# Expert matmuls of a two-layer diffusion block on one core: from split 128-slot products to float32 over four column groups with 96 slots

### What is the reference?

```python
def swiglu(h, w1, w3, w2):
    return (jax.nn.silu(h @ w1) * (h @ w3)) @ w2

def channel_mixer(h, l, ...):
    ...
    logits = (h @ moe_router[i]).astype(jnp.float32)        # h: 256 x 1024
    top_val, top_idx = lax.top_k(logits, TOP_K)             # 2 of 8
    gate = jax.nn.softmax(top_val, axis=-1)
    weight = jnp.einsum('...k,...ke->...e', gate, one_hot(top_idx))
    out = jnp.zeros_like(h)
    for e in range(N_EXPERTS):                              # w1, w3: 1024 x 2816, w2: 2816 x 1024
        out = out + weight[..., e:e + 1] * swiglu(h, moe_w1[i, e], moe_w3[i, e], moe_w2[i, e])
    return out
```

### What was edited?

The experts are no longer split. A plain float32 matmul takes 32 slots as its stationary tile and 256 weight columns as its moving one, and four such matmuls go to four groups of 32 columns of the array (output partitions 0, 32, 64 and 96). Each expert has 96 slots in place of 128, that is three groups of slots; they meet four chunks of the weights' columns, which makes twelve matmuls for every 128 rows of a unit, in three rounds of four. The last block of the up matrices is 192 columns wide. The overflow flag is set above 96 tokens, and then two more passes run. The ring has 14 slots, the first 11 of which are filled from the last projection of the layer on; units of even number are issued by SyncE, of odd number by GpSimd. The scattering product keeps its split.

```diff
-RAW, SPLIT = 6, 4
...
+CAP, GRP = 96, 32
+ROUNDS = 3
+FF_W = (256, 256, 192)
+UNIT_KB = 8
+SLOTS_KB = (48, 56, 64, 72, 80, 88, 96, 108, 116, 163, 171, 0, 8, 16)
+EARLY_SLOTS = 11
+RING = len(SLOTS_KB)
+SEQ = []
+for e_ in range(8):
+    SEQ += [(e_, "up1", 0), (e_, "up3", 0)] + [(e_ - 1, "down", 2)] * (e_ > 0)
+    SEQ += [(e_, "up1", 1), (e_, "up3", 1), (e_, "down", 0), (e_, "up1", 2), (e_, "up3", 2), (e_, "down", 1)]
+SEQ.append((7, "down", 2))
...
+        def part_out(bank, r, w):
+
+            return PS[:, bank + r // 2, r % 2 * BLK:r % 2 * BLK + w]
...
         @block.sync
...
-                def load_unit(e, j):
-                    kind, p, i = ORDER[j]
-                    x = e + 1 if j in NEXT else e
-                    sp.wait_ge(e_lo, place_of(g, e, before(j, RAW_AT)))
-                    src = unit((t["moe_w1"], t["moe_w3"], t["moe_w2"])[kind], x * NB + 2 * p + i)
-                    sp.dma_start(eraw[:, RAW_AT[j], :], src).then_inc(e_in[RAW_AT[j]], 16)
...
+                for e, kind, r in SEQ:
+                    for u in range(units_of(kind, r)):
+                        n = unit_at(g, e, kind, r) + u
+                        if n % 2:
+                            continue
+                        if n >= RING:
+                            sp.wait_ge(e_use, n - RING + 1)
...
+                        sp.dma_start(into, src).then_inc(e_in[n % RING], 16)
...
+            pool.wait_ge(m_lo, 8)
...
+                        if n % 2 == 0:
+                            continue
+                        if n >= RING:
+                            pool.wait_ge(e_use, n - RING + 1)
...
+                        pool.dma_start(into, src).then_inc(e_in[n % RING], 16)
...
         @block.scalar
...
-                def ehi(e, j, n):
-                    end = j == LAST_DOWN and isinstance(e, int) and e == NE - 1
-                    act.wait_ge(e_in[RAW_AT[j]], 16 * n)
-                    act.wait_ge(e_use, place_of(g, e, END_BEFORE if end else before(j, SPLIT_AT)))
-                    A(EH[:, END_SLOT if end else SPLIT_AT[j], :], eraw[:, RAW_AT[j], :], ACT.Copy).then_inc(e_hi, 1)
...
+                    A(sil[:, :, 0:FF_W[r]], up_out(0, FF_W[r]), ACT.Silu).then_inc(e_silu, 1)
...
-            TS(overi[:, 0:1], over[:, 0:1], P + 0.5, None, ALU.is_gt).then_inc(flag_ready, 1)
+            TS(overi[:, 0:1], over[:, 0:1], CAP + 0.5, None, ALU.is_gt).then_inc(flag_ready, 1)
...
-                def elo(e, j):
-                    dve.wait_ge(e_hi, place_of(g, e, j))
-                    s = END_SLOT if j == LAST_DOWN and e == NE - 1 else SPLIT_AT[j]
-                    TT(EL[:, s, :], eraw[:, RAW_AT[j], :], EH[:, s, :].bitcast(F32), ALU.subtract).then_inc(e_lo, 1)
...
+                    TT(mid[:, :, 0:w], sil[:, :, 0:w], up_out(2, w), ALU.mult).then_inc(e_mid, 1)
...
+                def arrived(n):
+                    pe.wait_ge(e_in[n % RING], 16 * (n // RING + 1))
+
+                def up(e, kind, r):
+                    n, m = unit_at(g, e, kind, r), ROUNDS * (NE * g + e) + r
+                    w, bank = FF_W[r], (0, 2)[kind == "up3"]
+                    if m:
+                        pe.wait_ge(e_mid if kind == "up3" else e_silu, m)
...
+                    for u in range(4):
+                        arrived(n + u)
+                        W = ering[(n + u) % RING][:, 0:8 * w].rearrange("p (k c f) -> p k c f", k=2, c=4)
+                        for kk in range(2):
+                            k = 2 * u + kk
+                            for rr in range(ROUNDS):
+                                o = part_out(bank, rr, w)
+                                for q in range(4):
+                                    s, c = (q, rr) if q < 3 else (rr, 3)
+                                    ins = MM(o[GRP * q:GRP * (q + 1), :], G[:, k, e % 2, GRP * s:GRP * (s + 1)], W[:, kk, c, :],
+                                             start=k == 0 and rr % 2 == 0, stop=k == DK - 1, skip_group_check=True)
+                        ins.then_inc(e_use, 1)
...
-                    n, w = (4, 512) if p < UPS - 1 else (8, BLK)
-                    for q in range(n):
-                        k = n * i + q
-                        c = slice(q * w, (q + 1) * w)
-                        MM(o[:, 0:w], G[:, 0, k, half, :], EH[:, s, c], start=k == 0, stop=False)
-                        MM(o[:, 0:w], G[:, 0, k, half, :], EL[:, s, c], start=False, stop=False)
-                        ins = MM(o[:, 0:w], G[:, 1, k, half, :], EH[:, s, c], start=False, stop=k == DK - 1)
-                    ins.then_inc(e_use, 1)
...
+                for e in range(NE):
+                    up(e, "up1", 0)
+                    if e:
+                        turn(e - 1, 2)
+                    up(e, "up3", 0)
+                    if e:
+                        down(e - 1, 2)
+                    else:
+                        scatter_turn()
+                    up(e, "up1", 1)
+                    turn(e, 0)
+                    up(e, "up3", 1)
+                    if e:
+                        scatter(e - 1, (0, 1))
+                    down(e, 0)
+                    if e:
+                        scatter(e - 1, (2, 3))
+                    up(e, "up1", 2)
+                    turn(e, 1)
+                    up(e, "up3", 2)
+                    if e % 2 and e < NE - 1:
+                        gather((e + 1) // 2)
+                    down(e, 1)
...
             with pe.If(pe.value_load(overi[0:1, 0:1], min_val=0, max_val=1) == 1):
                 experts(1)
+                experts(2)
```

More of the change, by code:

```diff
@@ L55, with units_of @@
 SHIFT1, SCALE1, GATE1, SHIFT2, SCALE2, GATE2 = range(6)
-RAW, SPLIT = 6, 4
[L59 to L93, removed]
+CAP, GRP = 96, 32
[10 more added lines that the diff above has]
+SEQ.append((7, "down", 2))
+def units_of(kind, r):
+    return 3 if kind == "down" and r == 2 else 4
+FIRST = {s_: sum(units_of(*q_[1:]) for q_ in SEQ[:i_]) for i_, s_ in enumerate(SEQ)}
+N_EXPERT_UNITS = sum(units_of(*q_[1:]) for q_ in SEQ)
 def unit_bases():
@@ L261, in build, with at @@
[L261 to L265, removed]
+        def at(name, kb, shape, dt=F32):
+            with ExitStack() as here:
+                if kb:
+                    sb(here, "gap_" + name, [P, int(kb * 256)])
+                return sb(here, name, shape, dt)
+        ering = [at(f"expert_units{n}", kb, [P, 2048]) for n, kb in enumerate(SLOTS_KB)]
@@ new lines, in build @@
+        HTH = at("moe_h_tokens_hi", 32, [P, 2, D], R32)
+        HTL = at("moe_h_tokens_lo", 40, [P, 2, D], R32)
+        tri = at("before", 124, [P, P])
+        iot = at("iota", 124.5, [P, ROUNDS * CAP])
+        RTH = at("router_hi", 126, [P, DK, NE], R32)
+        RTL = at("router_lo", 126.25, [P, DK, NE], R32)
+        logits = at("logits", 126.5, [P, 2, NE])
+        tv = at("top_values", 126.5625, [P, 2, 8])
+        ti = at("top_index", 126.625, [P, 2, 8], U32)
+        tif = at("top_index_f", 126.6875, [P, 2, 8])
@@ new lines, in build @@
+        gt = at("top_gates", 126.75, [P, 2, 4])
+        oh = at("one_hot", 126.8125, [P, 2, 4, NE])
+        msk = at("chosen", 127.0625, [P, 2, NE])
+        wex = at("expert_weight", 127.125, [P, 2, NE])
+        over = at("overflow", 127.1875, [P, NE])
+        overi = at("overflow_flag", 127.25, [P, NE], mybir.dt.int32)
+        rank = at("rank", 127.3125, [P, 2, NE])
+        wslot = at("slot_weight", 127.375, [P, NE])
+        mid = at("expert_mid", 127.5, [P, ROUNDS, BLK])
+        midT = at("expert_midT", 130.5, [P, 8, CAP])
@@ new lines, in build @@
+        mo_h = at("moe_h", 133.5, [P, DK, L])
+        selT = at("scatter", 133.5, [P, NE, L], R32)
+        RH = at("moe_h_hi", 141.5, [P, DK, L], R32)
+        RL = at("moe_h_lo", 149.5, [P, DK, L], R32)
+        YO = at("expert_out", 141.5, [P, D])
+        YH = at("expert_out_hi", 145.5, [P, D], R32)
+        YL = at("expert_out_lo", 149.5, [P, D], R32)
+        sil = at("expert_silu", 153.5, [P, ROUNDS, BLK])
+        G = at("gathered", 156.5, [P, DK, 2, CAP])
+        sel = at("select", 24, [P, 2, NE, CAP], R32)
@@ L348, in build, with unit_at, done_at, up_out @@
         items_before = [0, 16, 32, 48, 56]
[L350 to L363, removed]
+        def unit_at(g, e, kind, r):
+            return N_EXPERT_UNITS * g + FIRST[e, kind, r]
+        def done_at(g, e, kind, r):
+            return unit_at(g, e, kind, r) + units_of(kind, r)
+        def up_out(bank, w):
+            return PS[:, bank:bank + 2, :].rearrange("p b (r f) -> p (b r) f", f=BLK)[:, 0:ROUNDS, 0:w]
+        def part_out(bank, r, w):
+            return PS[:, bank + r // 2, r % 2 * BLK:r % 2 * BLK + w]
         block = top.enter_context(nc.Block())
@@ L523, in _, with experts @@
                     square_add(2 * l + 1, k)
-            pool.wait_ge(unit_done, n_units)
+            pool.wait_ge(unit_done, base[1]["wo"])
             load(tri[:], t["tri"], bias_in)
             load(iot[:], t["iota"], bias_in)
+            pool.wait_ge(m_lo, 8)
```

(274 more changed lines are left out.)

366 lines of the change are left out of this document (71 added, 295 removed).

### Where does the old version spend its time?

One profiled execution on the slowest core, in us unless ns is written; L12 is line 12 of the kernel. 1 busy time (PEld: TensorE's weight loads), 2 busy tenths in 40 slices (PEclk: granted clock), 3 DMA queues, 4 the chain that ended last, 5 costly groups with the idle time before them and its releaser, 6 DMA issues. The chain is left out here.

```text
span 2021.7 us, 24904 instructions
## 1 busy us (share of the span) xinstructions
PE 1936.7 (96%) x10016; PEld 1544.8 (76%) x10016; DVE 1241.4 (61%) x1205; ACT 980.7 (49%) x921; POOL 44.7 (2%) x57
## 2 busy tenths in 40 slices
PE   8999999998999999999998969999999999999996
PEld 3677766786788887768877958888888888888885
DVE  3454545446333332246546577897989798979895
ACT  4221144323343341134134456776777677767773
POOL 0000000002000001100000100000000000000000
PEclk9999999999999999999999988999999999999998
DMA  9621211143222247733222458897989799979992
GB/s 371 279 86 42 87 42 64 63 167 146 83 96 90 104 155 297 277 112 126 95 76 95 146 199 316 332 390 289 390 331 379 300 384 346 372 307 372 355 373 81
DMA packets 63110, 435.46 MB, mean 215 GB/s; under 512 B 7008, under 2 KB 8160, under 8 KB 13344
## 3 DMA queue, kind: packets, MB, share of 16 engines
q1 hardware_dynamic: 58112, 400.88, 51.9%
q0 software_dynamic: 4896, 33.13, 4.2%
HBM read 432.94 MB, written 1.05 MB: 215 GB/s over the span
## 5 line engine op out<-in xcount | busy, mean ns | idle before, releaser
L1293 DVE TENSOR_TENSOR expert_lo<-expert_raw,expert_hi 128x2048 fp32r<-128x2048 f32 x263 | 596.8, 2291 | 86.1 <-ACT expert_hi L801 84.9
L801 ACT ACTIVATE expert_hi<-expert_raw 128x2048 fp32r<-128x2048 f32 x263 | 502.7, 1918 | 126.7 <-PE psum L1892 72.8
L538 ACT ACTIVATE units_hi<-raw_units 128x2048 fp32r<-128x2048 f32 (+2 forms) x88 | 147.3, 1674 | 493.3 <-PE psum L1415 429.4
L925 DVE TENSOR_TENSOR units_lo<-raw_units,units_hi 128x2048 fp32r<-128x2048 f32 (+2 forms) x88 | 175.1, 1991 | 324.3 <-ACT units_hi L538 324.2
L1413 PE MATMUL psum<-h_hi,units_hi 128*128 128x512 f32 (+1 forms) x928 | 346.1, 373 | 13.0 <-DVE h_lo L971 5.9
L1415 PE MATMUL psum<-h_hi,units_lo 128*128 128x512 f32 (+1 forms) x928 | 334.4, 360 | 0.0
L1414 PE MATMUL psum<-h_lo,units_hi 128*128 128x512 f32 (+1 forms) x928 | 334.3, 360 | 0.0
L1890 PE MATMUL psum<-expert_hi,gathered_hi_lo 128*128 128x512 f32 (+1 forms) x768 | 291.8, 380 | 4.7 <-DVE expert_lo L1293 3.6
L1892 PE MATMUL psum<-expert_hi,gathered_hi_lo 128*128 128x512 f32 (+1 forms) x768 | 287.3, 374 | 0.0
L1891 PE MATMUL psum<-expert_lo,gathered_hi_lo 128*128 128x512 f32 (+1 forms) x768 | 287.1, 374 | 0.0
L1413 PEld LDWEIGHTS psum<-h_hi,units_hi 128*128 128x128 f32 x928 | 175.1, 189 | 61.7 <-issue 28.7
(11 more groups left out here) (270 smaller groups left out, 2443.9 us busy)
## 6 DMA issues: line engine op xcount, KB each, us to landing
expert_raw<-in_moe_w SPq DMA_DIRECT2D x264, 1024.0 KB, 6.5
raw_units<-in_w_in SPq DMA_DIRECT2D x40, 1024.0 KB, 4.8
mod_units<-in_w_mod POOLq DMA_DIRECT2D x24, 1024.0 KB, 10.4
raw_units<-in_ffn_w SPq DMA_DIRECT2D x22, 1024.0 KB, 4.8
raw_units<-in_ffn_w SPq DMA_DIRECT2D x16, 704.0 KB, 4.4
raw_units<-in_w_pab SPq DMA_DIRECT2D x16, 512.0 KB, 3.4
raw_units<-in_w_o SPq DMA_DIRECT2D x8, 1024.0 KB, 4.9
mod_units<-in_w_mod SPq DMA_DIRECT2D x4, 1024.0 KB, 16.2
```

The source lines that it names most:

```text
L801: A(EH[:, END_SLOT if end else SPLIT_AT[j], :], eraw[:, RAW_AT[j], :], ACT.Copy).then_inc(e_hi, 1)
L925: TT(WL[:, s, 0:n], raw[:, s, 0:n], WH[:, s, 0:n].bitcast(F32), ALU.subtract).then_inc(lo_done, 1)
L1293: TT(EL[:, s, :], eraw[:, RAW_AT[j], :], EH[:, s, :].bitcast(F32), ALU.subtract).then_inc(e_lo, 1)
```

### What were the times without the change?

| what | value |
| --- | --- |
| time, median of 3 runs | 2020.84 us (2019.08 to 2021.27) |
| span of the profiled execution | 2021.7 us |
| busy TensorE, whole span | 1936.7 us, 96% |
| busy VectorE, ScalarE, whole span | 1241.4 us (61%), 980.7 us (49%) |
| splitting expert weights: VectorE, ScalarE | 596.8 us (263 x 2291 ns), 502.7 us (263 x 1918 ns) |
| moved by DMA, whole span | 435.46 MB, mean 215 GB/s |

### What happened to the run time?

The kernel now needs 2.2% less time.

The changed kernel takes 1974.8 us (median of 4 runs, 1973.06 to 1978.41) against 2020.6 us: ratio 0.9777, 95% interval 0.9763 to 0.9791. It is faster by 46 us.

A forecast was written before the change was run, and what follows sets the result against it. The prediction took TensorE to bound the expert stage. From 2020.6 us, some 64 us saved by cheaper matmuls, less some 10 us for new waits, with a few us won at the start, gave 1967 us, between 1928 and 2012.

The forecast's parts named there:

- cheaper matmuls: Expert stage: an expert's matmuls fall from about 91 us to about 83 us, so eight experts save some 64 us.
- new waits: Some 10 us taken off the saving for waits that the change would add.
- The main cause: Expert stage: TensorE bounds it, busy 758.9 of 768 us; the removed splitting lies mostly behind the matmuls, whose cost decides.
- the price of one record: Expert matmuls in column groups: 52 ns a record, taken from 64 modulation records lasting 3.66 us.
- 91 us for the kernel before: Matmuls of one expert before the change: 372 of 512 columns 0.23 us apart, 48 of 256 columns 0.12 us apart.
- the first product: Start of the expert stage: it no longer waits for a low part, which wins a few us.
- The supply: DMA brings 34.6 MB for each expert in about 90 us, 385 GB/s, following closely without leading, helped by 14 slots.
- The strongest way to the other side: Expert matmuls, four times as many, need 60 ns a record: 96 us an expert, ending near 2060 us; slower had 0.17.

### Why was the prediction right in its outcome, and where its sum was off?

The prediction said 1967 us, in a range of 1928 to 2012: 64 us saved by cheaper matmuls, less 10 us for new waits. 1974.8 us was measured, so the direction and the range hold. But the matmuls saved less than half of the 64 us, and the waits had the wrong sign. That these two errors largely cancelled was luck: with the right price of a matmul and its 10 us for waits the sum would have been some 2002 us.

**The main cause, which was right.** The experts' stage is bound by TensorE before and after, and the change makes TensorE's work for a unit of weights a little cheaper: 2.72 us before (twelve float32r matmuls, 0.227 us from start to start) and 2.62 us after (twelve groups of four float32 records). Of the 50.5 us between the spans of the two profiles, the stage gave 48.8; 11.5 of these were idle time of TensorE (14.1 us before, 2.6 after), and 37 were TensorE's own work. That TensorE is the bound shows when it gets more to do: a fourth round of matmuls in the changed kernel added 223 us.

**Why float32 costs no more than the split form.** A float32 matmul of 512 columns left two records of 429 ns each when it ran full-width, against 227 ns for one of float32r: about four passes against one. The Trainium skill says the same: "FP8 and Floating Point Precision", section "TensorE Precision Notes", counts four passes for true float32; the trace agrees with 2 x 429 / 227 = 3.8. Before, three passes went over 128 slots; after, four go over 96: 3 x 128 = 4 x 96. So the two forms do about the same amount of array work, and a small gain is left. Where it lies, full-width float32 shows: with the 96 slots as one stationary tile a unit took 13.73 / 4 = 3.43 us, and three quarters of that, the share of 96 slots in 128, are 2.57 us. The column groups came within 2% of this (2.62 us), and the three float32r matmuls of before took 2.72. So it is the float32 form that is cheaper, 429 / 2 = 214 ns for half a record against 227 ns for a float32r matmul of the same 512 columns; the groups only spare the slots that are not used. Why the float32r matmuls lie 227 ns apart no run shows. The equality is not free to be moved: with a fourth round of matmuls, as 128 slots would need, the kernel took 2197.5 us, and with the 96 slots as one full-width tile 2177.9 us, both far slower than before the change.

**The term that was too large: the price of one record.** The prediction took 52 ns a record from 64 records of the modulation, an earlier product in the same form of four column groups. They lasted 3.66 us; without the last one's 0.38 us these are 3.28 us, and 63 distances in them are 52 ns each. But records of column groups do not start evenly here. Another stretch of the modulation, where the four groups read four tiles with names of their own, shows it (changed kernel, full clock; start us, length us):

```profile
37.81 0.38 PE L1391 MATMUL psum<-mod_units_a,svec 128*32 128x256 f32 x1
37.82 0.38 PE L1391 MATMUL psum<-mod_units_b,svec 128*32 128x256 f32 x1
37.82 0.38 PE L1391 MATMUL psum<-mod_units_c,svec 128*32 128x256 f32 x1
37.83 0.38 PE L1391 MATMUL psum<-mod_units_d,svec 128*32 128x256 f32 x1
38.03 0.38 PE L1391 MATMUL psum<-mod_units_a,svec 128*32 128x256 f32 x1
...
38.24 0.38 PE L1391 MATMUL psum<-mod_units_a,svec 128*32 128x256 f32 x1
...
38.46 0.38 PE L1391 MATMUL psum<-mod_units_a,svec 128*32 128x256 f32 x1
...
38.67 0.38 PE L1391 MATMUL psum<-mod_units_a,svec 128*32 128x256 f32 x1
...
38.89 0.38 PE L1391 MATMUL psum<-mod_units_a,svec 128*32 128x256 f32 x1
```

Four start within 0.02 us, and the next four 0.216 us later (38.89 - 37.81 = 1.08 us for five). 64 records are 16 such fours, so 3.28 us are 15 periods of 219 ns: 54.7 ns a record, which is what the experts show (10.50 us / 192). With it the matmuls of an expert cost 86.6 us and not the predicted 83: its blocks take 4 x 10.50 and 2 x 7.9 us for the up products and 2 x 10.50 and 7.9 us for the down ones. The prediction's 91 us for the kernel before was nearly right (372 matmuls of 512 columns at 0.227 us and 48 of 256 at 0.12 us are 90.2), so eight experts save 29 us at the full clock, not 64.

**The term with the wrong sign: the waits.** The prediction took off 10 us for new waits. There were next to none (2.6 us of idle time in all), and 11.5 us of old idle time went. Before, TensorE waited 3.6 us for a low part, at the third unit and not at the first product as the prediction had it; 2.9 us for VectorE and 2.5 us for ScalarE to copy gathered tokens; and 2.7 us for VectorE to add to the residual. With the old matmuls kept and most of the splitting left out, the kernel took 2008.1 us, 12 us less (ratio 0.9939, 0.9919 to 0.9960). Both kinds of waits for VectorE were gone there, so they came from its splitting. The 2.5 us for ScalarE stayed, so they did not come from ScalarE's. The kernel before has TensorE wait for ScalarE's copies right at the end of each gather, the changed one only after another product; that this order removed the wait is read from the two kernels, as no run changed the order alone.

**The rest.** Of the 37 us of cheaper work, 29 are the matmuls at the full clock. Some 5 us are, by estimate, the granted clock at the start of the stage. Before, it fell from 2.4 to 1.2 GHz twice: after the 3.6 us wait for the low part, and in the small products for the routing weights (32 of one column each, 6.2 us). A window that holds some of both levels shows a mean between them (windows of TensorE alone in the kernel before: us, busy, PEclk, DMA share, GB/s):

```profile
1206.00:1216.00 10.00, 8.97 (x40) 0.83 0.94 373
1216.00:1226.00 10.00, 9.73 (x40) 0.54 0.40 153
1226.00:1236.00 10.00, 10.00 (x45) 0.94 0.81 310
```

Below the full clock 1.7 + 4.6 + 0.6 = 6.9 us are missing here; after the change, where it fell only after those small products, it is 1.7 us, with 0.94 and 0.89 in two windows of 10 us. The other 3 us of the 37 were not taken apart, and neither was why the stage begins 3.5 us earlier.

**The supply, which was right.** The prediction had DMA follow closely without leading, helped by the longer ring. After the change TensorE waited for no unit, with 374 GB/s between 1250 and 1900 us. The longer ring and the second queue were not needed for it: with six slots and all units on SyncE's queue the kernel took 1973.6 us. The Trainium skill's "DMA: Bandwidth & Descriptors", section "Issuing engines are not separate DMA queues", says that DMAs started by several engines end at the same DMA engines. The run with one queue fits this but does not test it, as TensorE waited for no unit with one queue or with two.

**The strongest way to the other side did not come.** The prediction feared that four times as many matmul instructions could not be fed at 52 ns a record but need 60, and then end near 2060 us. 54.7 ns a record of 256 columns held in the stage, and TensorE's idle time put down to issue is 2.0 us.

### What carries over to other kernels?

Compare two forms of a product by passes times stationary columns that are really paid for (here 3 x 128 against 4 x 96) and by the price of a pass (227 against 214 to 219 ns), before counting what work another engine is spared: TensorE bounded this stage, and leaving out most of the 1100 us of splitting on two other engines was worth some 12 us. The column groups paid here only by the columns that they leave out: in four rounds they took 13.84 us for four units, as a full-width tile does (13.73 us). When a cost is read from a burst of grouped matmuls, count groups and the periods between them, not records.

### What was not expected of the hardware?

Four column groups of 32, each with its own loads of weights (110 ns a record) and its own float32 matmul, ran at 219 ns for every four records of 256 columns through the stage of 750 us. A full-width float32 record of 512 columns took 429 ns, or 2 x 214, so breaking the product up into four times as many small matmuls cost only 2%. The float32r matmuls of 512 columns in the kernel before lay 227 ns apart, more than either.
